# A two-layer hybrid retention and short-convolution backbone: order of the work at the start and at the border to the last up stage, and the PSUM banks of four of its units

### What is the reference?

```python
for l in range(DEPTH):                                   # DEPTH = 2
    mod_x = adaln_params(c, w_mod[l], b_mod[l])          # silu(cond) @ w_mod + b_mod: 9 sections of 1024
    mod_c = adaln_params(c_ctx[None], w_mod[l], b_mod[l])
    x = ffn_sublayer(x, mod_x, 0, norm_w[l, 0], ffn1_w_up[l], ffn1_w_down[l])
    ctx = ffn_sublayer(ctx, mod_c, 0, norm_w[l, 0], ffn1_w_up[l], ffn1_w_down[l])
    # ... projections w_in, retention, short convolution, gates ...
    x = x + mod_x[:, :, 5] * mixer_merge(o_x, *px[3:], conv_w[l], w_ret_out[l], w_conv_out[l], w_out[l])
    x = ffn_sublayer(x, mod_x, 2, norm_w[l, 2], ffn2_w_up[l], ffn2_w_down[l])
    # the context takes the same steps, except after its keys and values in the last layer
return rmsnorm(x, final_norm_w)

def ffn_sublayer(h, mod, i, norm_w, w_up, w_down):
    y = rmsnorm(h, norm_w) * (1.0 + mod[:, :, 3 * i + 1]) + mod[:, :, 3 * i]
    a, b = jnp.split(y @ w_up, 2, axis=-1)
    return h + 0.5 * mod[:, :, 3 * i + 2] * ((jax.nn.silu(a) * b) @ w_down)
```

### What was edited?

At the start, products of ones are put behind drained banks between the first modulation products, later ones are dropped, modulation products are issued in runs of up to four, and the splits of the first units move between the other operations of ScalarE and VectorE. At the border, the residual operations stand between the splits of units 0 to 3 of the last up stage, where they stood behind all four, and so do the squares and roots of ScalarE; the rows of t=1 are normalised two channel blocks earlier. Units 4 to 7 of the last up stage take banks 4 to 7 (the stage is the only up stage with `wide`), and its later units take all eight banks in turn.

```diff
@@ -204,14 +204,14 @@
             s.vec_acc = p.acc(6)
             s.rb_acc = p.acc(6)
             s.rows = [[p.acc(4), p.acc(5)] for g in range(4)]
-            s.cols_acc = [[p.acc(7), p.acc(7)][::-1] for g in range(4)]
+            s.cols_acc = [[p.acc(6), p.acc(7)] for g in range(4)]
             after.halves = []
         elif s.kind in ("up", "k"):
             totals(s.u, 4)
             s.acc = [p.acc(c % 4) for c in range(4)]
             for c in range(4, s.n):
                 totals(s.u + c, 1)
-                s.acc.append(p.acc(c % 4))
+                s.acc.append(p.acc(c % (8 if s.wide else 4)))
         elif s.kind == "q":
             s.acc = [p.acc(c % 4) for c in range(s.n)]
         elif s.kind == "v":
@@ -796,45 +796,43 @@
                                             ).then_inc(vec_turned, 1)
                     pe.wait_ge(sc_wide, 1)
                     modulation(0)
+                    drain_wait(pe, s.turn[0])
+                    keep_clock(3, s.turn[0].bank)
                     modulation(1)
                     bank_wait(pe, s.rb_acc)
                     pe.wait_ge(diag_done, 4)
                     mm(B[6][:], ONES[:], DIAG[:], start=True, stop=True).then_inc(rb0_done, 1)
                     columns(0, 1)
+                    drain_wait(pe, s.turn[6])
+                    keep_clock(5, s.turn[6].bank)
                     modulation(2)
+                    keep_clock(3, s.turn[6].bank)
                     modulation(3)
+                    keep_clock(2, s.turn[6].bank)
                     columns(0, 0)
-                    drain_wait(pe, s.rb_acc)
-                    keep_clock(5)
+                    drain_wait(pe, s.turn[7])
+                    keep_clock(5, s.turn[7].bank)
                     first_units((0, 1), (0,))
-                    first_units((0, 1), (1,))
                     modulation(4)
                     modulation(5)
+                    first_units((0, 1), (1,))
+                    columns(1, 1)
                     first_units((0, 1), (2,))
-                    columns(1, 1)
                     modulation(6)
                     modulation(7)
-                    keep_clock(2)
                     columns(1, 0)
-                    keep_clock(4)
-                    first_units((2,), (0, 1, 2))
-                    first_units((0, 1, 2), (3,))
-                    modulation(8)
-                    modulation(9)
+                    first_units((0, 1), (3,))
+                    first_units((2,), range(4))
                     first_units((3,), (0, 1))
+                    for b in range(8, 12):
+                        modulation(b)
+                    first_units((3,), (2, 3))
                     columns(2, 1)
-                    modulation(10)
-                    modulation(11)
-                    first_units((3,), (2,))
                     columns(2, 0)
-                    first_units((3,), (3,))
-                    modulation(12)
-                    modulation(13)
-                    first_units((4,), (0, 1))
+                    for b in range(12, 16):
+                        modulation(b)
+                    first_units((4,), range(4))
                     columns(3, 1)
-                    modulation(14)
-                    modulation(15)
-                    first_units((4,), (2, 3))
                     columns(3, 0)
                     first_units((5,), range(4))
                     first_units((6, 7), (0, 1))
@@ -1153,21 +1151,18 @@
                     h_copy(6)
                     split_upto(0)
                     rows_out(0, 0)
-                    y0(0)
-                    split_upto(1)
-                    y0(1)
+                    y0(0, 1)
                     split_upto(2)
                     rows_out(1, 1)
+                    split_upto(3)
                     rows_out(1, 0)
-                    split_upto(3)
                     y0(2, 3)
                     rows_out(2, 1)
                     rows_out(2, 0)
                     y0(4)
                     rows_out(3, 1)
-                    y0(5)
                     rows_out(3, 0)
-                    y0(6, 7)
+                    y0(5, 6, 7)
                 elif s.kind == "up":
                     for cc in range(s.n):
                         j, o = cc // 2, s.o + cc // 2
@@ -1198,22 +1193,24 @@
                         operand_hi(s, s.o + JF - 1, Z, s.acc[s.n - 1])
                 elif s.rows and s.kind == "out":
                     nx = follows(s)
-                    for cc in range(s.n):
-                        step(s.u + cc)
+                    split_upto(nx.u)
                     A(RT4[:, 3:4], EPST[:, 0:1], ACT.Sqrt)
-                    split_upto(nx.u + 3)
+                    split_upto(nx.u + 1)
                     row_square(0, 0, 0)
                     row_base(0, 0)
+                    split_upto(nx.u + 2)
                     row_square(0, 0, 1)
                     row_root(0, 0)
                     xn_rows(0)
+                    split_upto(nx.u + 3)
                     row_square(0, 1, 0)
                     row_base(0, 1)
                     y_rows(nx, 0, range(0, 5))
                     row_square(0, 1, 1)
-                    y_rows(nx, 0, range(5, KT))
                     row_root(0, 1)
+                    y_rows(nx, 0, range(5, 6))
                     xn_rows(1)
+                    y_rows(nx, 0, range(6, KT))
                     split_upto(nx.u + 4)
                     y_rows(nx, 1, range(KT))
                     split_upto(nx.u + 6)
@@ -1685,31 +1682,29 @@
                     xn(0, 1)
                     mods0(0, 1)
                     h_copy(5, 7)
+                    split_upto(0)
                     mods0(0, 0)
                     y0_full(0)
-                    split_upto(0)
                     y0_low(0)
                     y0_full(1)
-                    split_upto(1)
                     y0_low(1)
                     split_upto(2)
                     xn(2, 3)
                     mods0(1, 1)
+                    split_upto(3)
                     mods0(1, 0)
-                    split_upto(3)
                     y0_full(2)
                     y0_low(2)
                     y0_full(3)
                     y0_low(3)
-                    xn(4, 5)
+                    xn(4, 5, 6, 7)
                     mods0(2, 1)
-                    xn(6, 7)
                     mods0(2, 0)
                     y0_full(4)
                     y0_low(4)
-                    mods0(3, 1)
                     y0_full(5)
                     y0_low(5)
+                    mods0(3, 1)
                     mods0(3, 0)
                     y0_full(6, 7)
                     y0_low(6, 7)
@@ -1738,22 +1733,24 @@
                     operand_lo(s, s.o + JF - 1, Z)
                 elif s.rows and s.kind == "out":
                     nx = follows(s)
-                    for cc in range(s.n):
-                        step(s.u + cc)
                     norm_scale(nx)
                     dve.wait_ge(amul_done, 2 * norm_count[0])
                     dve.wait_ge(dense, 2)
-                    split_upto(nx.u + 3)
+                    split_upto(nx.u)
                     row_residual(s, 0, 0, 0)
+                    split_upto(nx.u + 1)
                     row_residual(s, 0, 0, 1)
+                    split_upto(nx.u + 2)
                     row_inverse(0, 0)
                     xn_rows(0)
                     row_residual(s, 0, 1, 0)
+                    split_upto(nx.u + 3)
                     norm_rows(nx, s, 0, range(0, 3))
                     row_residual(s, 0, 1, 1)
-                    norm_rows(nx, s, 0, range(3, KT))
+                    norm_rows(nx, s, 0, range(3, 6))
                     row_inverse(0, 1)
                     xn_rows(1)
+                    norm_rows(nx, s, 0, range(6, KT))
                     split_upto(nx.u + 4)
                     norm_rows(nx, s, 1, range(KT))
                     split_upto(nx.u + 6)
```

### What does the profiler show before the change?

How to read it: one execution, slowest core, us unless ns; L and a number is a source line. 1 busy time by engine, 2 the same in 40 slices (tenths; PEclk the granted TensorE clock), 3 DMA queues, 4 the chain that set the end, 5 groups by cost and what they waited for, 6 DMA issues and landing times.

```text
span 2165.4 us, 26548 instructions
## 1 busy us (share of the span) xinstructions
PE 2138.3 (99%) x10613; PEld 1808.6 (84%) x10613; DVE 1405.0 (65%) x1913; ACT 787.3 (36%) x1143; POOL 0.2 (0%) x4
## 2 busy tenths in 40 slices
PE   8999999999999999999999999999999999999998
PEld 6888888987888888888888888888889888888887
DVE  5677777546588873477777767633335578776765
ACT  4322222444322222242222233222224455555653
POOL 0000000000000000000000000000000000000000
PEclk9999999999999999999999999999999999999999
DMA  9655555430455553345555544433333537765664
GB/s 278 187 163 175 163 165 160 126 107 28 132 162 159 177 151 98 97 128 173 164 172 160 167 125 147 136 97 95 92 97 106 146 87 204 205 178 144 196 195 135
DMA packets 450911, 318.17 MB, mean 147 GB/s; under 512 B 10446, under 2 KB 425062, under 8 KB 450406
## 3 DMA queue, kind: packets, MB, share of 16 engines
q1 hardware_dynamic: 428988, 243.43, 38.9%
q10 hardware_dynamic: 21800, 73.03, 10.6%
HBM read 312.23 MB, written 1.05 MB: 145 GB/s over the span
## 4 chain that ended last, share of the span: by engine, by line
PE 90%; DVE 5%; ACT 3%; issue 1%; DMA 1%; SPq 0%; DVEq 0%; ACTq 0%
PE bank L586 22%; PE bank L588 22%; PE bank L587 22%; PE bank L584 9%; PE bank L585 4%; PE bank L868 2%; PE bank L901 1%; DVE LO L1426 1%; PE bank L653 1%; PE bank L654 1%; PE bank L655 1%; ACT HI L997 1%; PE bank L771 1%; PE bank L622 1%; ACT G L1284 1%
## 5 line engine op out<-in xcount | busy, mean ns | idle before, releaser
L1426 DVE TENSOR_TENSOR LO<-RAW,HI 128x1024 fp32r<-128x1024 f32 (+1 forms) x432 | 521.5, 1207 | 415.4 <-ACT HI L997 415.3
L997 ACT ACTIVATE HI<-RAW 128x1024 fp32r<-128x1024 f32 (+1 forms) x432 | 449.4, 1042 | 507.9 <-PE bank L588 468.9
L586 PE MATMUL bank<-Y,HI 128*128 128x512 f32 (+1 forms) x1504 | 573.8, 382 | 0.0
L588 PE MATMUL bank<-Y,LO 128*128 128x512 f32 (+1 forms) x1504 | 571.6, 380 | 0.0
L587 PE MATMUL bank<-Y,HI 128*128 128x512 f32 (+1 forms) x1504 | 571.6, 380 | 0.0
L588 PEld LDWEIGHTS bank<-Y,LO 128*128 128x128 f32 x1504 | 282.8, 188 | 53.8
L586 PEld LDWEIGHTS bank<-Y,HI 128*128 128x128 f32 x1504 | 282.9, 188 | 53.6 <-issue 0.7
L587 PEld LDWEIGHTS bank<-Y,HI 128*128 128x128 f32 x1504 | 282.9, 188 | 53.4 <-issue 0.2
L1437 DVE SCALAR_TENSOR_TENSOR MODACC<-MODRAW,SC,MODACC 128x1024 f32<-128x1024 f32 x224 | 277.1, 1278 | 0.4
L584 PE MATMUL bank<-Y,HI 128*128 128x512 f32 x704 | 246.0, 394 | 0.0
L586 PE MATMUL bank<-Z,HI 128*128 128x512 f32 (+1 forms) x594 | 217.9, 367 | 0.0
(11 more groups left out here) (253 smaller groups left out, 2290.6 us busy)
## 6 DMA issues: line engine op xcount, KB each, us to landing
RAW<-in_ffn_w_up_dram SPq DMA_DIRECT2D x176, 512.0 KB, 4.1
MODRAW<-in_w_mod_dram ACTq DMA_DIRECT2D x128, 512.0 KB, 3.7
RAW<-in_w_in_dram SPq DMA_DIRECT2D x128, 512.0 KB, 4.2
RAW<-in_ffn_w_down_dram SPq DMA_DIRECT2D x70, 512.0 KB, 4.1
RAW<-in_ffn_w_down_dram SPq DMA_DIRECT2D x24, 384.0 KB, 3.8
WM<-in_w_mod_dram SPq DMA_DIRECT2D x16, 512.0 KB, 8.3
RAW<-in_w_ret_out_dram SPq DMA_DIRECT2D x16, 512.0 KB, 4.5
RAW<-in_w_conv_out_dram SPq DMA_DIRECT2D x16, 512.0 KB, 4.5
```

The lines of the kernel that those rows point to most:

```text
L586: mm(bank, hi, X[:, k, 0, cols], start=first, stop=False)
L588: return mm(bank, lo, X[:, k, 0, cols], start=False, stop=end)
L997: A(weights(v, 0), raw_weights(v), ACT.Copy).then_inc(hi_done, 1)
L1426: V_.tensor_tensor(weights(v, 1), raw_weights(v), weights(v, 0).bitcast(F32), ALU.subtract).then_inc(lo_done, 1)
```

### What were the times without the change?

| what | value |
|---|---|
| median of 3 runs | 2169.28 us (2168.74 to 2170.78) |
| profiled execution, its own time | 2167.18 us |
| its span | 2165.4 us |
| TensorE busy | 2138.3 us (99%) |
| VectorE busy | 1405.0 us (65%) |
| ScalarE busy | 787.3 us (36%) |
| mean granted TensorE clock | 0.997 |
| HBM read | 312.23 MB, 145 GB/s over the span |

### Did it help?

The kernel needs nearly the same time, 0.37% less.

The changed kernel takes 2160.57 us (median of 5 runs, 2160.29 to 2164.66) against 2170.58 us of the kernel before (5 runs). The medians differ by 10.0 us. The ratio estimated from the runs is 0.9963, with a 95% interval of 0.9952 to 0.9974: about 8.0 us less, between 5.6 and 10.4 us. Against the 2169.28 us on which the forecast is based, the new time is 8.7 us less. The two profiled spans differ by 6.7 us (2165.4 and 2158.7 us); the profiled execution of before was itself 3.4 us under the median of its timed runs.

A forecast was written before the change was run, and what follows sets the result against it. The prediction took TensorE to bound the kernel, so only its idle time, products of ones and lower-clock stretches could be won. Border 4.0 us and start 4.0 us: 2169.3 less 8.0 gives 2161.3 us, range 2157.8 to 2165.6.

The forecast's parts named there:

- half of it from the border: At the border to the last up stage: removed waits and low clock, less about 2 us coming back, net 4.0 us.
- half from the start: At the kernel's start: fewer later products of ones, no half-clock stretch, modulation products covering waits, net 4.0 us.
- The main cause: At the border: residuals between splits make normalised rows ready before TensorE asks, removing its 4.29 us wait, counted as 4.3 us.
- The half clock at the border: Behind the border wait: the granted clock of 0.66 costs about another 1.5 us, which the change wins.
- About 2 us coming back through two waits: After the border: TensorE waits 0.8 us behind the fourth accumulator's residual and 1.3 us more behind the split before t=1 rows.
- the last up stage stays bound by TensorE and keeps the gains: Final up and down stages: both stay bound by TensorE and keep the gains of start and border; no loss given.
- fewer products of ones, no half clock, and modulation products that cover waits: At the start: six later ones and the half-clock stretch go, modulation products cover waits for Y and splits; net 4.0 us.
- That waits for splits remain: At the start: TensorE's waits for the third and fourth split remain under the new order; no size given.
- The strongest way to a slower kernel: Clock falls at start and border, merged modulation products and fourth split delay channel blocks: 2175 us; chance of slower 0.04.

### Why was the prediction right, and where it missed?

The forecast was 8 us less, from 2169.3 to 2161.3 us, half of it from the border and half from the start, and 2160.57 us was measured, 8.0 us less by the ratio of the runs (5.6 to 10.4 us). The causes were as forecast. Not all of their sizes were: in the profiled executions the border gave 1.6 us more, the start 0.7 us less, and the last up stage lost 2.0 us that the forecast did not have. That the sum fits so well is in part luck.

**The main cause.** TensorE bounds the kernel, and the change takes idle and low-clock time from it at two places. At the border to the last up stage VectorE had to split four weight blocks before it touched the first full accumulator, and TensorE stood 4.29 us for the normalised rows. With the residuals between the splits the first residual starts at 1952.70 instead of 1961.96, the wait is gone, and the first transpose of these rows comes 3.9 us earlier on top of the lead it already had. With the new start alone and the border as it was, the kernel took 2165.37 us, where the kernel before, timed beside it, took 2169.23 us (ratio 0.9987, 0.9977 to 0.9996), and TensorE still waited 4.07 us there. With both orders new and the banks as they were it took 2159.97 us (ratio 0.9964, 0.9951 to 0.9977). So the start's part is worth about 2.8 us (0.9 to 5.0) and the order at the border about 5.0 us (an estimate of 1.5 to 8.5 from the two intervals; 5.3 to 5.6 us by the starts of the same instructions in two pairs of traces).

**The half clock at the border: right.** The forecast put 1.5 us on the stretch behind the wait. Between the first transpose and the first row product the kernel before needed 4.5 us and the changed one 2.9 us, with the granted clock at 0.66 and at 1.00 in the stretch from 1965 to 1970 us. The difference is the forecast 1.5 us. In two other profiles with the old border the same stretch took 5.2 and 5.3 us, so the half clock cost 2.3 to 2.4 us there.

**About 2 us coming back through two waits: this step failed.** Two new waits of TensorE were forecast, 0.8 us behind the residual of the fourth accumulator and 1.3 us more than before in front of the rows of t=1. The first is absent and the second is 0.22 us, less than the 0.39 us it was. From the first row product to unit 4 the changed kernel took 16.6 us and the kernel before 16.7 us, so nothing came back there. The split that stands before the rows of t=1 began at 1969.17 instead of 1977.55 us, 8.4 us earlier, and TensorE was ahead by no more than that, so the wait behind it did not grow. Instead 0.56 us of waiting appeared ahead of the border, for a remainder of the output projection, in this execution. Up to unit 4 the border thus gives 5.6 us, not 4.0 us.

**A loss of 2.0 us that the forecast did not have.** It held that the last up stage stays bound by TensorE and keeps the gains. It is bound by TensorE, but its pace changed. In the kernel before a pair of products started every 0.347 us and in the changed kernel every 0.353 us, with no idle between them, and the 320 pairs took 112.71 instead of 110.69 us. The total came out near the forecast in part because this loss and the two waits that did not come are of about the same size; that is luck.

The banks alone do not decide it: with the changed orders and the old four banks the stage took 112.82 us, and with all eight banks and one 0.24 us wait in front of unit 4 it took 110.70 us. Nor does the new order at the border: with the old order and the new banks it took 112.71 us. In these profiles every stage that began without a wait was slow (the changed kernel, the banks alone, the kernel without ones, the kernel with a wait in its middle), and of four that began behind the 0.24 us wait for bank 0 or its like, three were fast (before, the start alone, the added wait) and one slow. A wait of 1.49 us put before unit 24 left the pace at 0.353 us. So the two rhythms are shown, and neither the banks nor the order at the border sets them by itself. That the short wait before unit 4 helps to enter the fast one fits these counts, and also the times with the wait added (2158.11 to 2158.80 us in four executions, against 2160.29 to 2164.66 us without it), but it is not proven: one stage was slow behind it. What sets the rhythm stays open. The bank change by itself is worth nothing that was measured: alone it gave a ratio of 0.9999 (0.9989 to 1.0009).

**The start: direction right, its 4.0 us neither confirmed nor excluded.** The forecast counted on fewer products of ones, no half clock, and modulation products that cover waits. Measured were 3.32, 2.84, 2.73, 2.53 and 1.26 us in five executions of the new start, against the profiled execution of before; a second execution of the old start was 1.5 us behind that one, and the timed runs give 2.8 us (0.9 to 5.0) for the new start alone. TensorE reaches the channel blocks without a gap from 32.90 us instead of 35.29 us. The clock's part is only partly shown. In the two executions of the old start the seven products behind the wait for the second channel block took 2.29 us (26.40 to 28.69) and 3.29 us (26.63 to 29.92) at a clock of half for part or all of the time. But the added ones were not needed to win this back: without them the clock was at half from 17 to 24 us, it was at 1.00 again from 26 us on, and the first up stage was still 3.19 us ahead of before. In that execution the lead came from what is left, the merged products, the earlier splits and the later ones that were dropped, which no run here takes apart.

That waits for splits remain was right in four of the six executions with the new start. There ScalarE's copy of the fourth unit waited for its load, which let it begin at 31.00 to 31.31 us; the column products' operand is written behind it, and TensorE waited 0.80 to 1.29 us for that operand. In the changed kernel's own profile and in the one without the ones the copy began at 30.48 and 30.62 us, and the 0.6 us wait at 32.2 us was for the modulation products' own way through ScalarE.

The strongest way to a slower kernel, a clock that falls at both places and merged products that come late, did not occur. The clock fell once in five executions of the whole new start with its ones, behind a wait of 1.29 us at about 32 us, where it did not fall behind waits of 1.26 and 1.27 us. Against these two executions it cost about 1.5 us.

### What carries over to other kernels?

Where a stage ends in accumulators that another engine must empty, and the next stage's weights need the same engine, put the residuals between the splits and not behind them all; the worth of that is read from the wait of TensorE and from the granted clock of the few microseconds behind it. In a kernel that TensorE bounds, compare the starts of the same instruction in two traces stage by stage, since the busy share stood at 99% on both sides while 8.8 us were won and 2.0 us lost. Try the removal of one short wait by itself before bundling it: the 0.24 us bank wait that was removed here bought nothing measurable.

### What did the runs show of the hardware?

The same 320 pairs of products, with the same weights and operands, run at 0.347 or 0.353 us a pair at a granted clock of 1.00, and the pace holds for the whole stage of more than 110 us. The rhythms repeat almost to the nanosecond: in the slow one steps of about 0.349, 0.350 and 0.361 us take turns, in the fast one 0.343 and 0.350 us or 0.346 and 0.347 us. All but 40 or 41 weight loads of the stage show 0.186 to 0.191 us, longer than the 0.11 to 0.12 us after which the 256-column product is followed by the next one. The Trainium skill ("TensorE: Matmul & The Clock Gate", section "Back-to-back issue gap") says that the spacing in a stream of weight loads and products is set by both. These traces agree in so far as the columns alone do not explain two paces of one stream; they do not show which of the two operations makes the difference.

How long the half clock lasts differs between executions of one code: with the old start it ended between 27 and 28 us in one profile and between 30 and 31 us in another (from the granted clocks of 0.64 from 26 to 28 us and 0.59 from 28 to 31 us), and unit 12 came 1.5 us later in the second. The same page of the Trainium skill ("What's actually happening") says that the number of products at the lower clock varies from run to run of one kernel, and these two traces agree. Comparing single profiles of such a kernel to better than 2 us thus needs the lead read before and behind the place of interest, and not the span.
